# One decoder layer on 8 cores: half of the down projection's columns by 7 block products for 8, scores' maximum taken with the mask, 1/sum applied by VectorE, and a new order of the work up to y

## The chip, the cores and the metric

One Trainium2 chip, a program on all 8 of its cores. Every core works on its own 256 tokens, and no core waits for another. The time is the device time of the slowest core in microseconds (us).

## What is computed

One layer for 2048 tokens of width 1024, in float32:

```python
xn = rms_norm(x, norm_mix); proj = xn @ w_in            # 1024 x 1792: q, k, v, conv h/b/c, memory q
attn = sliding_window_attention(q, k, v, sinks)         # 8 heads, window 128, q and k normed by head
conv = b_gate * (conv_w3(c_gate * h) + conv_b)          # 256 channels
mem  = memory_cross_attention(q_m, rms_norm(mem), ...)  # 4 heads, 256 memory tokens
x = x + concat(rms_norm(attn), rms_norm(conv), rms_norm(mem)) @ w_out
xn = rms_norm(x, norm_ffn)
return x + (silu(xn @ w_gate) * (xn @ w_up)) @ w_down   # hidden 2816
```

## The kernel before, in words

Each core has two tiles of 128 tokens (`t` is 0 or 1; the halo tile before them serves the keys and the convolution). The matmuls keep float32's precision in three passes: an operand is split into a high part (ScalarE rounds it to fp32r, `high`, L812) and a low part (VectorE subtracts, `low`, L1126), and `three_passes` (L154 to L156) adds high·high, high·low and low·high into one PSUM bank.

All weights come as 46 pieces of 128 x 2048 elements, 1 MB each, on SyncE's queue. Four raw slots and three split slots hold them: piece i+4 is loaded once `low(i)` has read its slot, and `high(i)` waits until PE has used piece i-3.

The order of each engine is written out by hand, and engines meet through semaphores. Up to about 117 us PE does the projections, the scores of 12 units of two heads (`scores`), the turning of their probabilities (`turn_probs`), values, and the output projection into x, which from then on is y. A unit's softmax goes from `maxima` (VectorE: mask added at L1210, maximum L1215, its negative L1216) to `exps` (ScalarE, L922), `invert` (VectorE, L1231), `scale_probs` (ScalarE, L933) and `turn_probs` (PE, L551). The query heads are normed by their 1/rms as the scalar of L1210; `refine` (POOL, L161 to L164) has sharpened that value by four small steps that wait for each other.

Then come 11 pairs (`PAIRS`) of 256 hidden columns. For pair p PE does `gate_up(p)`, 96 matmuls of 256 columns from two pieces, and then `down(p-1)`, 24 matmuls of 512 columns from one piece, into four banks that add up over all pairs. Between them VectorE and ScalarE make `hid_high` and `hid_low` of the pair and split the next three pieces. G and U of successive pairs use banks 4, 5 and 6, 7 in turn. After the last pair VectorE adds each bank to y (L1464), and SyncE stores it.

Of the kernel before, what the change touches and what calls it, by code (L numbers as in the profile page):

```python
# [7 lines left out]
F32 = mybir.dt.float32  # L8
# [6 lines left out]
P = 128  # L15
D = 1024
# [16 lines left out]
PAIRS = FF // (2 * P)  # L33
BANK = 512
# [103 lines left out]
def bank_uses():  # L138

    order = {b: [] for b in range(8)}  # L140
    order[0] = ["x1a", "a0", "qT0"] + [f"p{j}" for j in range(0, 12, 2)] + ["y0a", "ry", "d00"]
    order[1] = ["x1b", "q1", "qT1"] + [f"p{j}" for j in range(1, 12, 2)] + ["y0b", "d01"]
    order[2] = ["x2a", "m0a", "m1a", "kv0", "h1", "pv0", "pv1", "mpv0", "mpv1", "y1a", "d10"]
    order[3] = ["x2b", "m0b", "m1b", "kv1", "c1", "stat_conv", "stat_attn0", "stat_attn1", "stat_mem0", "stat_mem1", "y1b", "d11"]
    order[4] = ["x0a", "q2", "mqT"] + [f"s{j}" for j in range(0, 12, 2)] + ["attn10", "mem10"] + [f"G{p}" for p in range(1, PAIRS, 2)]
    order[5] = ["x0b", "rB"] + [f"s{j}" for j in range(1, 12, 2)] + ["attn11", "mem11"] + [f"U{p}" for p in range(1, PAIRS, 2)]
    order[6] = ["a1", "h0", "b0", "conv00", "conv01", "attn00", "mem00"] + [f"G{p}" for p in range(0, PAIRS, 2)]
    order[7] = ["a2", "kT", "c0", "kmT", "b1", "conv10", "conv11", "attn01", "mem01"] + [f"U{p}" for p in range(0, PAIRS, 2)]
    return order

# [28 lines left out]
def memory(nc, keep):  # L179
# [31 lines left out]
    m.pr = sb("probs", [P, HEADS + MEM_HEADS, KEYS + 1])  # L211

    o = overlay(nc, keep, [("proj_sq", [P, T, V0], F32), ("halo_sq", [P, P], F32)], [("mix_sq", [P, DC, TOK], F32)])
    m.psq, m.hsq, m.msq = o["proj_sq"], o["halo_sq"], o["mix_sq"]

# [30 lines left out]
def build(nc, d, out):  # L246
    with ExitStack() as ctx:
# [23 lines left out]
        s.k_normed, s.km_normed = sem("k_normed"), sem("km_normed")  # L271
        s.diag_ready = sem("diag_ready")
        s.max_ready, s.exp_ready, s.rcp_ready, s.probs_ready = sem("max_ready"), sem("exp_ready"), sem("rcp_ready"), sem("probs_ready")
        s.mix_folded, s.conv_ready, s.convl_ready, s.mix_squared = sem("mix_folded"), sem("conv_ready"), sem("convl_ready"), sem("mix_squared")
        s.yh_ready, s.yl_ready, s.ydiag_ready, s.yB_ready = sem("yh_ready"), sem("yl_ready"), sem("ydiag_ready"), sem("yB_ready")
        s.silu_ready, s.hid_ready = sem("silu_ready"), sem("hid_ready")
        s.hh_ready, s.hl_ready, s.y_final, s.stored = sem("hh_ready"), sem("hl_ready"), sem("y_final"), sem("stored")
# [52 lines left out]

        with nc.Block() as block:
            @block.sync
            def _(sp):
                def load(i):
                    if i >= RAW_SLOTS:

                        wait_split(sp, i - RAW_SLOTS)
                    sp.dma_start(m.raw[:, i % RAW_SLOTS, :], d["pieces"][i]).then_inc(s.raw_in[i % RAW_SLOTS], 16)
# [47 lines left out]
            def _(pe):  # L386
# [273 lines left out]
                def down(p, t):  # L660

                    i = down_piece(p)
                    if t == 0:
                        wait_split(pe, i)
                    pe.wait_ge(s.hl_ready, p + 1)
                    for n in range(2):
                        use = U[f"d{t}{n}"]
                        if p == 0:
                            pe.wait_ge(s.yl_ready, 4 * len(SPLIT_Y))
                            pe.wait_ge(s.yB_ready, 1)  # L670
                        for c in range(2):
                            at = slice(c * D + n * BANK, c * D + (n + 1) * BANK)
                            done = three_passes(pe, use[:, :], m.hh[:, p % 2, c, own(t)], m.hl[:, p % 2, c, own(t)],
# [930 lines left out]
```

## Time and profile before

| | |
|---|---|
| median of 3 runs | 313.54 us (312.41, 313.54 and 350.22) |
| the profiled execution | 312.23 us |
| its span on the slowest core (core 1) | 310.1 us |
| spans of the 8 cores | 308.5 to 310.1 us |
| granted TensorE clock | 0.998 to 1.000 on every core |

The profile is of one execution, on its slowest core. Its span is from the first to the last instruction; 2.1 us of the execution's time lie around it. The run of 350.22 us is one of a disturbed chip. Busy time of PE says little by itself: the records of successive matmuls overlap, so the distance from start to start is what one costs.

### The profile page before, as it was taken

How to read it: one execution, taken by the hardware profiler on the slowest of the kernel's cores; microseconds unless marked ns; L12 is line 12 of the kernel's file. 1: busy time of each engine (PE TensorE's matmuls, PEld its weight loads, DVE VectorE, ACT ScalarE, POOL GpSimd, SP SyncE). 2: the span in 40 equal slices, each digit the busy share in tenths (PEclk: the TensorE clock that was granted, in tenths of full speed). 3: DMA queues.
4: the chain of work that ended last, by engine and by line, in shares of the span. 5: the costliest groups of instructions: out<-in, count | busy, mean ns of one | idle time of the engine just before them, and what ended most of it. 6: DMA issues, size and time to landing. Idle time of an engine off the chain costs nothing.

```text
span 310.1 us, 4906 instructions; the slowest of 8 cores (308.5 to 310.1 us)
## 1 busy us (share of the span) xinstructions
PE 299.3 (97%) x1993; PEld 266.7 (86%) x1993; DVE 194.2 (63%) x248; ACT 169.0 (55%) x260; POOL 22.5 (7%) x67
## 2 busy tenths in 40 slices
PE   2999999999999999999999999999999999999995
PEld 2868887898777888998999989898989999998984
DVE  0659774988888479659365554547283655645443
ACT  1548978896897958475352443533433525335300
POOL 1000052013312220100000000000000000000000
PEclk9999999999999999999999999999999999999999
DMA  6999995564006161645746473554644464730003
GB/s 161 221 338 309 351 341 190 157 246 139 2 2 224 55 226 41 231 176 187 238 153 236 137 271 137 201 207 146 228 169 165 165 215 146 262 137 0 0 2 135
DMA packets 9382, 53.89 MB, mean 174 GB/s; under 512 B 1168, under 2 KB 1296, under 8 KB 3600
## 3 DMA queue, kind: packets, MB, share of 16 engines
q1 hardware_dynamic: 9360, 53.58, 50.6%
q8 instruction: 16, 0.26, 0.3%
q14 instruction: 6, 0.05, 0.0%
HBM read 52.52 MB, written 1.05 MB: 173 GB/s over the span
## 4 chain that ended last, share of the span: by engine, by line
PE 88%; DMA 4%; SPq 2%; ACT 2%; POOL 1%; issue 1%; DVE 0%; ACTq 0%; DVEq 0%
PE bank L154 26%; PE bank L155 26%; PE bank L156 26%; DMA weights_raw<-in_pieces 4%; PE bank L540 2%; PE bank L551 2%; PE bank L565 1%; PE bank L395 1%; SPq L353 1%; PE bank L428 1%; PE bank L432 1%; PE bank L430 1%; POOL rstd_km L164 1%; PE bank L578 1%; ACT probs L922 1%
## 5 line engine op out<-in xcount | busy, mean ns | idle before, releaser
L812 ACT ACTIVATE weights_high<-weights_raw 128x2048 fp32r<-128x2048 f32 x44 | 83.9, 1913 | 76.3 <-PE bank L156 76.0
L1126 DVE TENSOR_TENSOR weights_low<-weights_raw,weights_high 128x2048 fp32r<-128x2048 f32 x44 | 100.6, 2286 | 34.3 <-ACT weights_high L812 34.3
L154 PE MATMUL bank<-y_high,weights_high 128*128 128x256 f32 x352 | 99.2, 282 | 0.0
L156 PE MATMUL bank<-y_high,weights_low 128*128 128x256 f32 x352 | 98.9, 281 | 0.0
L155 PE MATMUL bank<-y_low,weights_high 128*128 128x256 f32 x352 | 98.9, 281 | 0.0
L154 PEld LDWEIGHTS bank<-y_high,weights_high 128*128 128x128 f32 x352 | 66.3, 188 | 0.7 <-issue 0.3
L155 PEld LDWEIGHTS bank<-y_low,weights_high 128*128 128x128 f32 x352 | 66.3, 188 | 0.4
L156 PEld LDWEIGHTS bank<-y_high,weights_low 128*128 128x128 f32 x352 | 66.3, 188 | 0.0
L155 PE MATMUL bank<-weights_low,hid_high 128*128 128x512 f32 x88 | 34.8, 395 | 0.0
L156 PE MATMUL bank<-weights_high,hid_low 128*128 128x512 f32 x88 | 34.8, 395 | 0.0
L154 PE MATMUL bank<-weights_high,hid_high 128*128 128x512 f32 x88 | 34.8, 395 | 0.0
L1321 DVE TENSOR_TENSOR silu_gate<-bank,rstd_row 128x512 f32<-128x512 f32 x11 | 7.6, 690 | 38.9 <-PE bank L156 38.0
L156 PEld LDWEIGHTS bank<-weights_high,hid_low 128*128 128x128 f32 x88 | 16.5, 187 | 4.0
L154 PEld LDWEIGHTS bank<-weights_high,hid_high 128*128 128x128 f32 x88 | 16.5, 188 | 3.6
L155 PEld LDWEIGHTS bank<-weights_low,hid_high 128*128 128x128 f32 x88 | 16.5, 188 | 3.5
L979 ACT ACTIVATE silu_gate<-silu_gate 128x512 f32<-128x512 f32 x11 | 7.0, 633 | 15.5 <-DVE silu_gate L1321 15.5
L154 PE MATMUL bank<-x_high,weights_high 128*128 128x258 f32 (+1 forms) x48 | 14.0, 292 | 0.0
L154 PE MATMUL bank<-weights_high,mix_high 128*128 128x512 f32 x32 | 13.5, 423 | 0.0
L155 PE MATMUL bank<-x_low,weights_high 128*128 128x258 f32 (+1 forms) x48 | 13.5, 282 | 0.0
L156 PE MATMUL bank<-x_high,weights_low 128*128 128x258 f32 (+1 forms) x48 | 13.5, 282 | 0.0
L156 PE MATMUL bank<-weights_high,mix_low 128*128 128x512 f32 x32 | 12.6, 395 | 0.0
L155 PE MATMUL bank<-weights_low,mix_high 128*128 128x512 f32 x32 | 12.6, 394 | 0.0
(209 smaller groups left out, 419.3 us busy)
## 6 DMA issues: line engine op xcount, KB each, us to landing
weights_raw<-in_pieces SPq DMA_DIRECT2D x44, 1024.0 KB, 5.4
weights_raw<-in_pieces SPq DMA_DIRECT2D x8, 256.0 KB, 10.0
mask<-in_masks SPq DMA_DIRECT2D x1, 1536.0 KB, 17.0
mem_rows<-in_mem SPq DMA_DIRECT2D x2, 512.0 KB, 14.1
out<-x_then_y SPq DMA_DIRECT2D x4, 256.0 KB, 2.2
x_then_y<-in_x SPq DMA_DIRECT2D x2, 256.0 KB, 4.6
x_then_y<-in_x SPq DMA_DIRECT2D x1, 512.0 KB, 9.5
halo_rows<-in_x SPq DMA_DIRECT2D x1, 512.0 KB, 10.8
```

Source lines behind the costliest of these rows:

```text
L154: pe.matmul(out, sh, mh, start=start, stop=False)
L155: pe.matmul(out, sh, ml, start=False, stop=False)
L156: return pe.matmul(out, sl, mh, start=False, stop=stop)
L164: return pool.tensor_tensor(z, z, t, ALU.mult)
L353: sp.dma_start(m.raw[:, i, part], d["pieces"][i][:, part]).then_inc(s.chunk_in[i][c], 16)
L395: last = pe.transpose(use[:, c * P:(c + 1) * P], of[:, (at + c) * P:(at + c + 1) * P], m.ident[:, :])
L540: done = pe.matmul(use[:, n * KEYS:(n + 1) * KEYS], q, keys, start=True, stop=True)
L551: last = pe.transpose(use[:, (2 * b + n) * P:(2 * b + n + 1) * P], m.pr[:, unit_slots(u) + n, b * P:(b + 1) * P], m.ident[:, :])
L812: act.activation(weights(m.wh, i), m.raw[:, i % RAW_SLOTS, :], ACT.Copy).then_inc(s.high_ready, 1)
L979: act.activation(m.sg[:, :, :], m.sg[:, :, :], ACT.Silu).then_inc(s.silu_ready, 1)
L1126: dve.tensor_tensor(weights(m.wl, i), m.raw[:, i % RAW_SLOTS, :], weights(m.wh, i), ALU.subtract).then_inc(s.low_ready, 1)
L1321: dve.tensor_tensor(m.sg[:, :, :], by_token(use[:, :]), row(), ALU.mult).then_inc(use.emptied, 1)
```

## The change

**Down projection.** For the first 9 pairs (`BY_SEVEN`) the left 512 of the 1024 output columns are computed as the product of a 2 x 2 block matrix (two token tiles by two hidden chunks) and another (two hidden chunks by two halves of 256 columns) with 7 block products for 8. It needs four sums of weight blocks (`sum_weights`), four of hidden blocks (`sum_hidden`), their high and low parts, and, once, 12 additions of the seven accumulated products to y (`add_products`). The right 512 columns are done as before. The products take four banks, so that G and U of all pairs but pair 1 use banks 6 and 7. The raw slot of a down piece comes free only when its sums have been made.

**Up to y.** The query heads are multiplied by 1/rms on POOL before they are turned; the mask is added and the row's maximum taken by one operation; VectorE multiplies by 1/sum, right after it has inverted the sum. PE's, ScalarE's, VectorE's and POOL's orders up to y are new.

```diff
+BY_SEVEN = PAIRS - 2
+HALF_BANK = 256
-    order[6] = [..., "mem00"] + [f"G{p}" for p in range(0, PAIRS, 2)]
+    order[6] = [..., "mem00"] + [f"G{p}" for p in range(PAIRS) if p != 1]
+SEVEN = ["m12", "m12", "m34", "m34", "m56", "m56", "m7"]
...
+        def sum_weights(engine, steps, p):
+            i = down_piece(p)
+            engine.wait_ge(s.raw_in[i % RAW_SLOTS], raw_count(i))
...
+            steps.then_wait(engine.tensor_tensor(t1, b12, b11, ALU.subtract))
+            steps.then_wait(engine.tensor_tensor(t2, b22, t1, ALU.subtract))
+            engine.tensor_tensor(t3, b22, b12, ALU.subtract)
+            engine.tensor_tensor(t4, b21, t2, ALU.subtract).then_inc(s.w_summed, 1)
+        def sum_hidden(engine, steps, p):
+            engine.wait_ge(s.hid_ready, p + 1)
...
+            steps.then_wait(engine.tensor_tensor(s1, a21, a22, ALU.add))
+            steps.then_wait(engine.tensor_tensor(s2, s1, a11, ALU.subtract))
+            engine.tensor_tensor(s3, a11, a21, ALU.subtract)
+            engine.tensor_tensor(s4, a12, s2, ALU.subtract).then_inc(s.h_summed, 1)
 # SyncE, load(i)
                         wait_split(sp, i - RAW_SLOTS)
+                        if i - RAW_SLOTS in [down_piece(p) for p in range(BY_SEVEN)]:
+                            sp.wait_ge(s.w_summed, ...)
 # PE
+                def down_by_seven(p):
+                    wait_split(pe, i)
+                    pe.wait_ge(s.hl_ready, p + 1)
+                    if p == 0:
+                        U["d01"].wait_free(pe)
+                    down_bank(p, 0, 1)
+                    pe.wait_ge(s.hsl_ready, p + 1)
+                    pe.wait_ge(s.wsl_ready, p + 1)
+                    factors_of = [(a(0, 0), b(0, 0)), (a(0, 1), b(1, 0)), (sa(3), b(1, 1)), (a(1, 1), sb(3)),
+                                  (sa(0), sb(0)), (sa(1), sb(1)), (sa(2), sb(2))]
+                    for k, (of_h, of_w) in enumerate(factors_of):
+                        use, right = U[SEVEN[k]], k % 2
+                        done = three_passes(pe, use[:, right * HALF_BANK:(right + 1) * HALF_BANK], ...)
...
+                    if p == 0:
+                        U["d11"].wait_free(pe)
+                    down_bank(p, 1, 1).then_inc(s.piece_used, 1)
-                    U[f"q{t + 1}"].wait_read(pe)
+                    pe.wait_ge(s.q_normed, t + 1)
 # ScalarE: scale_probs is gone; new are
+                def high_h_sums(p):
+                    act.wait_ge(s.h_summed, p + 1)
+                    act.activation(m.hsh[:, :, :], m.hs[:, :, :], ACT.Copy).then_inc(s.hsh_ready, 1)
+                def high_w_sums(p):
+                    act.wait_ge(s.w_summed, p + 1)
+                    act.activation(m.wsh[:, :, :], m.ws[:, :, :], ACT.Copy).then_inc(s.wsh_ready, 1)
                         if i < PIECES:
                             high(i)
+                    if p - 1 < BY_SEVEN:
+                        high_h_sums(p - 1)
+                        high_w_sums(p - 1)
                     silu(p)
 # VectorE, maxima and invert
-                            last = dve.scalar_tensor_tensor(out=m.pr[...], in0=use[...], scalar=r, in1=mask, op0=ALU.mult, op1=ALU.add)
+                            last = dve.tensor_tensor_reduce(out=m.pr[...], in0=use[...],
+                                                            in1=mask, scale=1.0, scalar=MASKED, op0=ALU.add, op1=ALU.max,
+                                                            accum_out=m.mx[:, h + n:h + n + 1])
-                        steps.then_wait(dve.tensor_reduce(m.mx[:, h:h + 2], m.pr[:, h:h + 2, 0:KEYS], AX_X, ALU.max))
-                    dve.reciprocal(m.rr[:, h:h + 2], m.rs[:, h:h + 2]).then_inc(s.rcp_ready, 1)
+                    steps.then_wait(dve.reciprocal(m.rr[:, h:h + 2], m.rs[:, h:h + 2]))
+                    for n in range(2):
+                        last = dve.tensor_scalar(m.pr[:, h + n, 0:KEYS], m.pr[:, h + n, 0:KEYS], m.rr[:, h + n:h + n + 1], None, ALU.mult)
+                    last.then_inc(s.probs_ready, 1)
 # POOL
                 refine("q")
+                normed_q(0)
+                normed_q(1)
                 refine("xm")
...
                 refine("y")
+                sum_weights(pool, steps, 0)
+                sum_hidden(pool, steps, 0)
```

`take_kv(0)` on ScalarE (the copy of `mem_kv` that `refine("xm")` must precede) stood behind the queries' copy `take_qT(0)`; it now stands ahead of it, and PE's first `scores` come after all of `project_mem`.

What this makes of three places of the program follows. First PE, in the down projection of one pair: before, the first 6 of 24 rows that differ only in their banks (0 to 3).

```order
L154 MATMUL bank0<-weights_high,hid_high 128x512
L155 MATMUL bank0<-weights_low,hid_high 128x512
L156 MATMUL bank0<-weights_high,hid_low 128x512
L154 MATMUL bank0<-weights_high,hid_high 128x512
L155 MATMUL bank0<-weights_low,hid_high 128x512
L156 MATMUL bank0<-weights_high,hid_low 128x512
```

Now, from the last pass of the right half of tile 0 to the fifth product (`h_sums` and `w_sums` are the sums of hidden and of weight blocks):

```order
L161 MATMUL bank4<-weights_high,hid_low 128x512
L159 MATMUL bank0<-weights_high,hid_high 128x256
L160 MATMUL bank0<-weights_low,hid_high 128x256
L161 MATMUL bank0<-weights_high,hid_low 128x256
L159 MATMUL bank0<-weights_high,hid_high 128x256
L160 MATMUL bank0<-weights_low,hid_high 128x256
L161 MATMUL bank0<-weights_high,hid_low 128x256
L159 MATMUL bank1<-weights_high,h_sums_high 128x256
L160 MATMUL bank1<-weights_low,h_sums_high 128x256
L161 MATMUL bank1<-weights_high,h_sums_low 128x256
L159 MATMUL bank1<-w_sums_high,hid_high 128x256
```

12 matmuls of 512 columns stay (6 ahead, 6 behind), and 21 of 256 columns stand where 12 of 512 stood.

Second VectorE, in one turn of the loop over pairs, before:

```order
L1126 TENSOR_TENSOR weights_low<-weights_raw,weights_high 128x2048
L1321 TENSOR_TENSOR silu_gate<-bank,rstd_row 128x512
L1126 TENSOR_TENSOR weights_low<-weights_raw,weights_high 128x2048
L1326 TENSOR_TENSOR up_scaled<-bank,rstd_row 128x512
L1331 TENSOR_TENSOR hidden<-up_scaled,silu_gate 128x512
L1126 TENSOR_TENSOR weights_low<-weights_raw,weights_high 128x2048
L1335 TENSOR_TENSOR hid_low<-hidden,hid_high 128x512
```

The same turn now, up to the first of the four sums of hidden blocks (three more of them, a piece and `hid_low` follow):

```order
L1210 TENSOR_TENSOR weights_low<-weights_raw,weights_high 128x2048
L353 TENSOR_TENSOR w_sums<-weights_raw 128x256
L354 TENSOR_TENSOR w_sums<-weights_raw,w_sums 128x256
L355 TENSOR_TENSOR w_sums<-weights_raw 128x256
L356 TENSOR_TENSOR w_sums<-weights_raw,w_sums 128x256
L1422 TENSOR_TENSOR h_sums_low<-h_sums,h_sums_high 128x512
L1407 TENSOR_TENSOR silu_gate<-bank,rstd_row 128x512
L1426 TENSOR_TENSOR w_sums_low<-w_sums,w_sums_high 128x1024
L1210 TENSOR_TENSOR weights_low<-weights_raw,weights_high 128x2048
L1412 TENSOR_TENSOR up_scaled<-bank,rstd_row 128x512
L1418 TENSOR_TENSOR hidden<-up_scaled,silu_gate 128x512
L365 TENSOR_TENSOR h_sums<-hidden 128x128
```

Ten instructions of VectorE are new in each turn.

Third POOL, where it sharpens the queries' and the memory's 1/rms; before:

```order
L164 TENSOR_TENSOR rstd_q<-rstd_q,log_q 128x24
L161 TENSOR_TENSOR log_xm<-rstd_xm 128x2
L162 TENSOR_TENSOR log_xm<-log_xm,mean_sq_xm 128x2
L163 TENSOR_TENSOR log_xm<-cols,log_xm 128x2
L164 TENSOR_TENSOR rstd_xm<-rstd_xm,log_xm 128x2
```

And now:

```order
L169 TENSOR_TENSOR rstd_q<-rstd_q,log_q 128x24
L1610 TENSOR_TENSOR proj<-proj,rstd_q 128x512 x2
L166 TENSOR_TENSOR log_xm<-rstd_xm 128x2
L167 TENSOR_TENSOR log_xm<-log_xm,mean_sq_xm 128x2
L168 TENSOR_TENSOR log_xm<-cols,log_xm 128x2
L169 TENSOR_TENSOR rstd_xm<-rstd_xm,log_xm 128x2
```

Two multiplications of 128 x 512 stand ahead of the memory's chain. On VectorE two whole pieces (`low(6)` and `low(7)`) have moved at the same time from behind the first maxima to ahead of them.

## Rows read from the trace of the kernel before

**Rows 1.** The page: busy times by engine, granted clock by slice, and the chain.

```profile
PE 299.3 (97%) x1993; PEld 266.7 (86%) x1993; DVE 194.2 (63%) x248; ACT 169.0 (55%) x260; POOL 22.5 (7%) x67
...
PEclk9999999999999999999999999999999999999999
...
PE 88%; DMA 4%; SPq 2%; ACT 2%; POOL 1%; issue 1%; DVE 0%; ACTq 0%; DVEq 0%
```

**Rows 2.** Waits of PE: engine line waited for: us, times, longest.

```profile
PE bank L395 <- DMA x_then_y<-in_x: 6.0, 1, 6.0
...
PE bank L395 <- DVE x_then_y L1291: 0.5, 1, 0.5
PE bank L505 <- POOL mem_kv L1479: 0.3, 1, 0.3
```

**Rows 3.** Timeline of PE over one pair: start us, length us, instruction.

```profile
199.40 0.28 PE L154 MATMUL bank<-y_high,weights_high 128*128 128x256 f32 x1
...
210.64 0.28 PE L156 MATMUL bank<-y_high,weights_low 128*128 128x256 f32 x1
210.76 0.39 PE L154 MATMUL bank<-weights_high,hid_high 128*128 128x512 f32 x1
...
216.36 0.28 PE L154 MATMUL bank<-y_high,weights_high 128*128 128x256 f32 x1
```

**Rows 4.** Timeline of VectorE over another pair.

```profile
157.24 0.69 DVE L1321 TENSOR_TENSOR silu_gate<-bank,rstd_row 128x512 f32<-128x512 f32 x1 [4.22 <-PE bank L156]
157.85 2.28 DVE L1126 TENSOR_TENSOR weights_low<-weights_raw,weights_high 128x2048 fp32r<-128x2048 f32 x1
...
174.21 0.69 DVE L1321 TENSOR_TENSOR silu_gate<-bank,rstd_row 128x512 f32<-128x512 f32 x1 [4.22 <-PE bank L156]
```

**Rows 5.** Timeline of ScalarE over the same pair.

```profile
161.97 0.61 ACT L985 ACTIVATE hid_high<-hidden 128x512 fp32r<-128x512 f32 x1
```

**Rows 6.** VectorE by groups and form: count, busy us, mean ns, idle before.

```profile
L1210 DVE SCALAR_TENSOR_TENSOR probs<-bank,rstd_q,mask 128x256 f32<-128x256 f32 x16 | 7.0, 476 | 5.2 <-PE bank L540 5.0 <-DVE conv_out L1265 0.2
...
L1215 DVE TENSOR_REDUCE row_max<-probs 128x2 f32<-128x512 f32 x8 | 5.5, 686 | 0.3
...
L1265 DVE TENSOR_TENSOR conv_out<-bank,conv_sum 128x256 f32<-128x256 f32 x2 | 0.8, 424 | 0.8 <-PE bank L156 0.7
...
L1251 DVE TENSOR_SCALAR conv_sum<-conv_u,cols 128x256 f32<-128x256 f32 x2 | 0.6, 339 | 0.0
```

**Rows 7.** Timeline of POOL: a multiplication, first and last step of a chain, a last step, two multiplications.

```profile
43.15 0.40 POOL L1479 TENSOR_TENSOR halo_kv<-halo_kv,rstd_k 128x128 f32<-128x128 f32 x1
...
48.82 0.23 POOL L161 TENSOR_TENSOR log_q<-rstd_q 128x24 f32<-128x24 f32 x1 [4.56 <-ACT rstd_q L852]
...
49.75 0.23 POOL L164 TENSOR_TENSOR rstd_q<-rstd_q,log_q 128x24 f32<-128x24 f32 x1
...
68.83 2.16 POOL L164 TENSOR_TENSOR rstd_km<-rstd_km,log_km 128x8 f32<-128x8 f32 x1
71.07 1.18 POOL L1479 TENSOR_TENSOR mem_kv<-mem_kv,rstd_km 128x256 f32<-128x256 f32 x2
```

**Rows 8.** Timeline of VectorE beside the last two of them.

```profile
68.65 2.28 DVE L1126 TENSOR_TENSOR weights_low<-weights_raw,weights_high 128x2048 fp32r<-128x2048 f32 x1
70.85 0.87 DVE L1210 SCALAR_TENSOR_TENSOR probs<-bank,rstd_q,mask 128x256 f32<-128x256 f32 x2
```

**Rows 9.** Timeline of ScalarE ahead of pieces 6 and 7.

```profile
44.46 1.06 ACT L829 ACTIVATE probs<-mem_rows 128x1024 f32<-128x1024 f32 x1
...
46.60 0.18 ACT L829 ACTIVATION_READ_ACCUMULATOR probs<-mem_rows 128x1 f32 x1
...
48.98 3.70 ACT L812 ACTIVATE weights_high<-weights_raw 128x2048 fp32r<-128x2048 f32 x2
```

**Rows 10.** Timeline of PE, the first matmuls behind transposes and small float32 ones.

```profile
46.75 0.48 PE L154 MATMUL bank<-weights_high,mem_high 128*128 128x512 f32 x1
47.07 0.40 PE L155 MATMUL bank<-weights_low,mem_high 128*128 128x512 f32 x1
```

More of the change, by code:

```diff
@@ L658, in y_rstd_row, with down_bank @@
                     last.then_inc(use.filled, 1)
[L660 to L664, printed above, removed]
-                    pe.wait_ge(s.hl_ready, p + 1)
[L666 to L673, printed above, removed]
-                                                weights(m.wh, i)[:, at], weights(m.wl, i)[:, at],
-                                                p == 0 and c == 0, p == PAIRS - 1 and c == 1)
-                        if p == PAIRS - 1:
-                            done.then_inc(use.filled, 1)
-                    if p < PAIRS - 1 and t == T - 1:
-                        done.then_inc(s.piece_used, 1)
+                def down_bank(p, t, n):
+                    i, use = down_piece(p), U[f"d{t}{n}"]
+                    first = 0 if n else BY_SEVEN
+                    for c in range(2):
+                        at = slice(c * D + n * BANK, c * D + (n + 1) * BANK)
+                        done = three_passes(pe, use[:, :], m.hh[:, p % 2, c, own(t)], m.hl[:, p % 2, c, own(t)],
+                                            weights(m.wh, i)[:, at], weights(m.wl, i)[:, at],
+                                            p == first and c == 0, p == PAIRS - 1 and c == 1)
+                    if p == PAIRS - 1:
+                        done.then_inc(use.filled, 1)
+                    return done
@@ L721, in _ @@
                 project_q(3, 1)
+                rstd_row()
+                project_mem(4, 0)
+                project_mem(4, 1)
+                project_mem(5, 0)
+                turn_k()
+                conv_toks, own_toks = slice(P - HIST, SLOTS * P), slice(P, SLOTS * P)
                 turn_q(0)
-                project_mem(4, 0)
+                turn_q(1)
                 turn_mq()
-                turn_k()
-                rstd_row()
-                project_mem(4, 1)
-                conv_toks, own_toks = slice(P - HIST, SLOTS * P), slice(P, SLOTS * P)
+                project_mem(5, 1)
@@ L797, in _ @@
                                 gate_up(p, half, which, k)
-                    for t in range(T):
-                        down(p - 1, t)
-                for t in range(T):
-                    down(PAIRS - 1, t)
+                    if p - 1 < BY_SEVEN:
+                        down_by_seven(p - 1)
+                    else:
+                        down(p - 1)
+                down(PAIRS - 1)
             @block.scalar
@@ L1400, in _ @@
                 low_conv()
-                invert(6)
+                invert(5)
                 group_means("conv")
-                low_mix("pv0", range(0, 4), 0, "attn0")
-                invert(7)
                 maxima(8)
@@ L1407, in _ @@
                 add("conv", 0, 0, None)
+                invert(6)
+                invert(7)
+                low_mix("pv0", range(0, 4), 0, "attn0")
+                invert(8)
+                invert(9)
                 add("conv", 1, 0, None)
+                low(10)
+                group_means("attn0")
                 add("conv", 0, 1, None)
-                group_means("attn0")
-                low(10)
-                invert(8)
-                add("conv", 1, 1, None)
-                invert(9)
-                low(11)
                 maxima(10)
@@ L1455, in _ @@
                     hidden(p)
+                    if p < BY_SEVEN:
+                        sum_hidden(dve, steps, p)
                     if 3 * p + 16 < PIECES:
```

266 lines of the change are left out of this document (167 added, 99 removed).

## Prediction

> **What bounds the kernel now.** I read the page first. PE is busy for 97% of the span, the chain that ended last runs through it for 88%, and its granted clock is at the upper of its two levels (2.4 GHz) in every slice [rows 1]. Then PE's waits: once the first tokens are in, the longest are 0.5 and 0.3 us [rows 2]. So PE's own work is the bound, and the change can win only by giving PE less of it, or lose by making PE wait. What PE's work costs is seen in the distances between starts, since the lengths overlap. In one pair 96 matmuls of 256 columns take from 199.40 to 210.76, which is 0.1183 us each, and 24 of 512 columns from 210.76 to 216.36, 0.2333 us each [rows 3]. A matmul of half the width costs half: twice 0.1183 is only 0.003 above 0.2333. Between the two kinds no time is lost (210.64 to 210.76).
>
> **The seven products.** In a pair 12 matmuls of 512 columns go (2.800 us) and 21 of 256 come (21 x 0.1183 = 2.485 us). PE is given 0.315 us back in each of 9 pairs, 2.84 us in all. One eighth of the products of half the columns is a small part of a pair of 16.97 us, from one scaling of G to the next [rows 4], which becomes 16.65.
>
> The Trainium skill speaks against this: "TensorE: Matmul & The Clock Gate", "Back-to-back issue gap", gives a sustained spacing of 131 ns at 512 columns and 81 ns at 128. An estimate between them puts 256 columns at about 98 ns, so that 21 x 98 = 2.06 us would replace 12 x 131 = 1.57 us, and the seven products would cost 4.4 us over 9 pairs. The trace does not agree for these operands: its spacings are 118 and 233 ns.
>
> **What the sums cost the other engines.** VectorE gets ten new instructions in a turn. The nearest rows: 128x2048 with both inputs in SBUF takes 2.28 us, 128x512 takes 0.69 [rows 4], 128x256 takes 0.424 [rows 6]; so four weight sums are 4 x 0.42 plus two waits on itself, 1.75 us; four hidden sums of 128x128 are some 0.28 each, 1.1 us; the low parts are 0.65 (512 elements) and about 1.15 (1024). That is 4.65 us on top of three pieces (3 x 2.2), and four operations of 0.65, together 9.2: 13.9 of 16.65 us. ScalarE gets two high parts, 0.6 us [rows 5] and 1.06 us for 1024 elements [rows 9], and is far from full.
>
> Does it fit in time, not only in sum? I lay out a turn from the start of `gate_up(p)` at 0; PE is done with the first of its pieces at 5.7, has G at 8.5, U at 11.4, and the seven products begin at 12.8, behind the right half of tile 0. ScalarE: the down piece's high part 0 to 1.9, waits until 5.7 for a split slot, next piece to 7.6, high sums to 8.3 and 9.2. VectorE: the down piece 1.95 to 4.2, weight sums to 5.9, waits for ScalarE until 8.3, low hidden sums to 8.95, G scaled to 9.6, low weight sums to 10.8, a piece to 13.0, U and hidden to 14.4, hidden sums to 15.5, a piece to 17.7, `hid_low` to 18.3. The last is 1.7 into the next turn, whose first work is ready at 1.95. So the loop closes. PE needs the sums at 12.8 and has them at 10.8; it needs the next G piece at 16.65 and has it at 13.0; bank 6, now used by every G, is free at 9.6. VectorE has the wait from 5.9 to 8.3 in hand, about 2.5 us a turn: the cover that hides the sums. Were it gone, each further microsecond would be a microsecond of PE in some 8 turns.
>
> The first turn is tighter, since its sums are made late: on POOL for the weights, and its hidden sums stand between VectorE's big steps. Laid out in the same way from the old times, the low weight sums are ready about 0.65 us before PE asks, and banks 4 and 5 (G and U of pair 1, now wanted for the down projection) about 0.3 us before. I count nothing, and up to 1 us for the range. `add_products`, 12 x 0.42 = 5 us of VectorE at most, lies beside the last `gate_up` (11.4 us), from about 4.2 to 8.9; then come the last G and hidden parts, still ahead of PE. It costs nothing. The tail is unchanged.
>
> The raw slot of a down piece comes free at 5.9 instead of 4.2 in a turn; SyncE's next load, queued behind that wait, is wanted at 22.3. It is hidden.
>
> **The work up to y.** PE's matmuls are the same ones. There are about four fewer changes between fp32r matmuls and float32 transposes; each costs 0.09 us, the first start to start of 0.32 instead of 0.233 [rows 10], so 0.35 us are won. Of the waits, the 0.3 us on POOL's `mem_kv` (with its surroundings about 0.45) should go, as `turn_km` stands later; the 0.5 us on y before `turn_y` stays, since that order is the same. So the most that can be won here is about 0.8 us.
>
> Against it stands the new place of the queries' norm. What the trace shows of POOL: a step of 8 elements took 2.16 us, where one of 24 elements took 0.23 elsewhere, from 68.83 to 70.99, while VectorE subtracted a piece from 68.65 to 70.93 [rows 7, 8]. POOL does not get through beneath `low`. In the changed order ScalarE has done the memory's squares by 46.75 [rows 9], the roots of q and xm by 47.5, and its two pieces then end at 49.35 and 51.2, as it no longer waits for kT and mqT. VectorE, with no maxima to do yet, subtracts both: 49.4 to 51.7 and on. POOL's chain for q begins at 47.3 and takes 1.15 us (48.82 to 49.98 in the old one [rows 7]); the two multiplications of 128x512 are some 0.97 us each (0.40 at 128 columns and 0.59 at 256 [rows 7], continued). The first ends at 49.45. The second is caught by `low(6)`, or delays it; the memory's chain behind it is caught by `low(7)`, and ends near 56.0. On ScalarE `take_kv(0)` waits for that chain, and kT and qT(0) are queued behind it: qT is ready at about 57.75. PE, counted from the old 46.75 [rows 10] with three `project_mem` (12 x 0.2333 = 2.80 each), `turn_q(1)` and one more change of kind, would begin its first scores at 55.9. So PE waits there about 1.8 us, of it perhaps 0.65 already at `turn_q(1)`.
>
> Behind that place I followed the softmax unit by unit. A unit of maxima cost 0.88 + 0.69 + 0.16 us less overlap, 1.71. The fused operation is not in the trace. From below it is the 0.424 us of a plain sum of bank and mask, from above the sum of the two it replaces, 0.476 + 0.343 [rows 6]. I take 0.5 with the reading of its result, as it is nearest to L1210 (same bank, mask and output): 1.2 us a unit, 0.5 less. The multiplication by 1/sum is 0.339 us at most in VectorE [rows 6]; an `invert` becomes 0.75 us instead of 0.1. In sum VectorE has 8 x 0.5 less and 12 x 0.65 more, ScalarE loses 12 x 0.9 us. With these PE finds the first probabilities about 0.2 us late and the rest in time, and comes to `turn_y` about 1.0 us later than before. The terms say much the same: 1.8 + 0.2 - 0.45 - 0.35 = 1.2. I take the 1.0 that the laid order gives. At the upper price each window unit takes 0.6 us more, and with four units in a row ahead of the probabilities PE wants, about 2.5 us more would show.
>
> **The sum**, against the profiled execution of 312.2 us (span 310.1): 312.2 - 2.84 + 1.0 = 310.4 us. That execution is 1.3 us below the median of the runs shown.
>
> **The rivals.**
> - POOL gets through. If the chains for q and xm end as they would alone (near 51.6), PE waits for nothing new: 312.2 - 2.84 - 0.8 = 308.6. For it: a POOL multiplication may go ahead of `low(6)`, they are ready within 0.1 us of each other. Against it: the memory's chain has four steps with waits between, so that one of VectorE's pieces catches it either way.
> - The fused maximum is dear. Price 0.82 for 0.5: 310.4 + 2.5 = 312.9, no gain.
> - Slower: VectorE becomes the bound of the pairs. Place: between the wait at 5.9 and `hid_low`; point from which it decides: 2.5 us more in a turn than the 4.65 I count, that is, the new instructions taking over one and a half times their rows. If they took twice (9.3), each of 8 turns would gain 2.1 us: 310.4 + 17 = 327. For it: eight short operations, four of them waiting for the one before. Against it: all have rows of their kind.
> - The seven products give nothing. The point from which they do is 2.800/21 = 0.133 us a matmul; at that, 313.2. For it: operands now come from six tiles. Against it: 96 matmuls of that shape in every pair run at 0.118. By the Trainium skill's figures above (the same section on the issue gap) it would be 312.2 + 4.4 + 1.0 = 317.6.
>
> **How the numbers follow.** Forecast 0.47; POOL gets through 0.24; dear maximum, or other waits of 2 to 3 us up to y, 0.17; VectorE the bound 0.06; no gain from the products 0.06. The predicted time is 310.4. The range goes from the first rival to the second, with 0.3 us for the medians' own scatter: 308.3 to 313.2. Against a measurement that tells about 2% (6.2 us) from no change, faster needs under 306.2, which no case gives: 0.02. Slower comes from VectorE as the bound and a little of the products: 0.06. Within 2% is the rest, 0.92.
>
> **What would show it.** In the pairs: starts of the gate matmuls 16.65 us apart instead of 16.97, no PE wait on `w_sums_low`, VectorE about 84% busy with a wait left in each turn. Up to y: a PE wait of about 1.8 us ahead of the first scores, POOL steps of about 2 us beneath the two pieces near 50 to 55 us, PE at `turn_y` near 116.8 instead of 115.8. I am wrong if PE waits in every pair, if the 256-column matmuls of the sums lie further apart than 0.12 us, or if the work up to y ends before 115 us or after 119.

## The result, and the profile after

| | before | after |
|---|---|---|
| median of 13 runs each | 313.40 us | 311.88 us |
| ratio, with its 95% interval | | 0.9932 (0.9904 to 0.9960) |
| profiled execution | 312.23 us | 310.84 us |
| span of its slowest core (core 1 in both) | 310.1 us | 309.0 us |

The kernel is about 2 us faster: less than 2%, but an interval that excludes no change. (Disturbed runs count in the medians but not in the ratios: here 329.79 and 335.79 us of after and 350.22 of before, below one of before at 331.96, two of e2 at 346.30 and 348.36, and one of e8 at 351.32, whose time is that of its other run.) The page of the kernel after, with the rows that answer to [rows 1]:

```profile
PE 296.4 (96%) x2074; PEld 269.4 (87%) x2074; DVE 236.6 (77%) x374; ACT 174.4 (56%) x254; POOL 32.7 (11%) x77
...
PE 90%; DMA 3%; POOL 3%; ACT 2%; issue 1%; SPq 1%; DVE 0%; ACTq 0%; DVEq 0%
```

VectorE has 42 us more work, PE 81 more matmuls and 3 us less work, and the chain still runs through PE. POOL's share of the chain has grown from 1% to 3%. PE's waits (engine, line, what was waited for, us, times, longest) say where:

```profile
PE bank L436 <- DMA x_then_y<-in_x: 4.1, 1, 4.1
PE bank L469 <- ACT weights_high L906: 3.2, 1, 3.2
PE bank L581 <- ACT kT L972: 1.0, 1, 1.0
PE bank L436 <- POOL proj L1610: 0.6, 1, 0.6
PE bank L436 <- DVE x_then_y L1377: 0.5, 1, 0.5
```

The first two are the arrival of the first tokens and pieces. The next two are new: 1.0 us just before the first scores and 0.6 at `turn_q(1)`, the turning of the second tile's queries ahead of them. The wait on POOL's `mem_kv` of [rows 2] is gone, and none is on the sums of the seven products.

To see where the time went, the span is cut at five starts on PE. They are the same on all eight cores within 0.1 us, so one execution measures each stretch well, far better than the total, which also holds the first data's arrival (the q projection ends between 39.5 and 43.3 us by core and execution; on core 1 at 42.14 before and 43.25 after):

| us | end of the q projection to first scores | the same to `turn_y` | `turn_y` to first down matmul | first down matmul to the end of the last |
|---|---|---|---|---|
| before | 7.57 | 73.65 | 27.14 | 163.84 |
| after | 15.55 | 74.53 | 27.15 | 160.71 |

The work up to y lost 0.88 us and the pairs won 3.13: 2.25 us in all. On core 1 the later end of the q projection takes 1.11 of it back: 310.1 + 1.11 - 2.25 = 308.96, the span of 309.0. (The first scores come 8 us later mostly because the changed order puts other work ahead of them; the column is for comparing orders that are alike.)

The 1.11 us of core 1 are no cost of the change: e4 and e5 below run the same program up to there and end the q projection at 40.19 to 42.31 on their cores. On core 1 of after PE had waited 3.17 us for the first high part, and from 12.8 to 15.8 us its granted clock was 0.50, the lower of its two levels (1.2 GHz). Six matmuls of 512 columns took 2.73 us there (12.89 to 15.62), where six at 0.2333 take 1.40.

**The seven products in the trace.** PE in the middle of a pair of the kernel after, to be held against [rows 3]:

```profile
211.23 0.28 PE L161 MATMUL bank<-y_high,weights_low 128*128 128x256 f32 x1
211.35 0.39 PE L159 MATMUL bank<-weights_high,hid_high 128*128 128x512 f32 x1
...
212.75 0.28 PE L159 MATMUL bank<-weights_high,hid_high 128*128 128x256 f32 x1
...
213.45 0.28 PE L159 MATMUL bank<-weights_high,h_sums_high 128*128 128x256 f32 x1
...
213.81 0.28 PE L159 MATMUL bank<-w_sums_high,hid_high 128*128 128x256 f32 x1
...
215.22 0.40 PE L159 MATMUL bank<-weights_high,hid_high 128*128 128x512 f32 x1
```

The 21 matmuls take from 212.75 to 215.22: 2.47 us, 0.1176 each. Other pairs show 2.43, 0.1157 each. Six tiles as operands, two halves of a bank and the changes of width cost nothing that the starts show. The gate matmuls of successive pairs start 16.58 and 16.64 us apart in turn, 16.61 on average, against 16.96.

**VectorE's turn**, to be held against [rows 4]:

```profile
218.83 2.29 DVE L1210 TENSOR_TENSOR weights_low<-weights_raw,weights_high 128x2048 fp32r<-128x2048 f32 x1 [0.50 <-ACT weights_high L900]
221.04 0.42 DVE L353 TENSOR_TENSOR w_sums<-weights_raw 128x256 f32<-128x256 f32 x1
...
222.29 0.42 DVE L356 TENSOR_TENSOR w_sums<-weights_raw,w_sums 128x256 f32<-128x256 f32 x1
225.03 0.69 DVE L1422 TENSOR_TENSOR h_sums_low<-h_sums,h_sums_high 128x512 fp32r<-128x512 f32 x1 [2.31 <-ACT h_sums_high L1072]
...
226.24 1.22 DVE L1426 TENSOR_TENSOR w_sums_low<-w_sums,w_sums_high 128x1024 fp32r<-128x1024 f32 x1
```

The waits left in a turn are 2.31 and 0.50 us; VectorE is busy for the other 13.8 of 16.61 us, 83%. The low weight sums end at 227.46; PE begins `down_by_seven` at 227.98 with the right half, and the seven products six matmuls of 0.2333 later, at 229.38, 1.9 us after the sums.

**Ahead of the first scores.** POOL and, beside it, VectorE and ScalarE:

```profile
49.43 0.24 POOL L169 TENSOR_TENSOR rstd_q<-rstd_q,log_q 128x24 f32<-128x24 f32 x1
49.75 4.09 POOL L1610 TENSOR_TENSOR proj<-proj,rstd_q 128x512 f32<-128x512 f32 x2
53.80 2.24 POOL L166 TENSOR_TENSOR log_xm<-rstd_xm 128x2 f32<-128x2 f32 x1
...
56.66 0.20 POOL L169 TENSOR_TENSOR rstd_xm<-rstd_xm,log_xm 128x2 f32<-128x2 f32 x1
```

```profile
50.59 5.40 DVE L1210 TENSOR_TENSOR weights_low<-weights_raw,weights_high 128x2048 fp32r<-128x2048 f32 x2 [2.33 <-ACT weights_high L900]
```

```profile
56.95 0.69 ACT L986 ACTIVATE mem_kv<-bank,rstd_xm 128x512 f32<-128x512 f32 x1 [1.18 <-POOL rstd_xm L169]
57.54 0.57 ACT L972 ACTIVATE kT<-bank,cols 128x384 f32<-128x384 f32 x1
58.00 0.69 ACT L972 ACTIVATE qT<-bank,q_gains_scaled 128x512 f32<-128x512 f32 x1
```

An element-wise step of two elements takes 2.24 us on POOL, and VectorE's two subtractions 5.40 us where two take 4.49 elsewhere. Taken one by one, the second multiplication and the second piece are the long ones:

```profile
50.59 2.35 DVE L1210 TENSOR_TENSOR weights_low<-weights_raw,weights_high 128x2048 fp32r<-128x2048 f32 x1 [2.33 <-ACT weights_high L900]
50.75 3.09 POOL L1610 TENSOR_TENSOR proj<-proj,rstd_q 128x512 f32<-128x512 f32 x1
52.86 3.13 DVE L1210 TENSOR_TENSOR weights_low<-weights_raw,weights_high 128x2048 fp32r<-128x2048 f32 x1
```

The first piece, the second multiplication, the second piece and the chain's first step end at 52.94, 53.84, 55.99 and 56.04. Each long one ends about its own length (1.03 or 2.28 us) behind the one before it, as if it had only begun there; the tiny step ends with the second piece. PE's two waits are the result: `turn_q(1)` for the second multiplication (0.65), the first scores for qT, queued on ScalarE behind the memory's chain (1.00).

### The profile page after: what moved, and what is told of

Same layout as the page of the kernel before. It is cut to its first block, busy times and chain, and to the rows that moved or that the text cites. A ratio compares the mean times of both kernels' runs of the same rounds, so it can differ in the third digit from the quotient of the medians.

```text
span 309.0 us, 5257 instructions; the slowest of 8 cores (306.7 to 309.0 us)
## 1 busy us (share of the span) xinstructions
PE 296.4 (96%) x2074; PEld 269.4 (87%) x2074; DVE 236.6 (77%) x374; ACT 174.4 (56%) x254; POOL 32.7 (11%) x77
## 4 chain that ended last, share of the span: by engine, by line
PE 90%; DMA 3%; POOL 3%; ACT 2%; issue 1%; SPq 1%; DVE 0%; ACTq 0%; DVEq 0%
PE bank L159 26%; PE bank L160 25%; PE bank L161 25%; DMA weights_raw<-in_pieces 3%; PE bank L581 2%; PE bank L592 2%; PE bank L469 2%; PE bank L471 2%; PE bank L473 2%; PE bank L436 2%; POOL proj L1610 1%; PE bank L606 1%; POOL log_xm L166 1%; ACT probs L917 1%; PE bank L619 1%
## 5 line engine op out<-in xcount | busy, mean ns | idle before, releaser
L159 PE MATMUL bank<-weights_high,hid_high 128*128 128x512 f32 (+1 forms) x70 | 25.6, 366 | 0.0
L160 PE MATMUL bank<-weights_low,hid_high 128*128 128x512 f32 (+1 forms) x70 | 25.6, 365 | 0.0
L161 PE MATMUL bank<-weights_high,hid_low 128*128 128x512 f32 (+1 forms) x70 | 25.5, 365 | 0.0
L1422 DVE TENSOR_TENSOR h_sums_low<-h_sums,h_sums_high 128x512 fp32r<-128x512 f32 x9 | 6.2, 693 | 17.9 <-ACT h_sums_high L1072 17.9
L161 PEld LDWEIGHTS bank<-weights_high,hid_low 128*128 128x128 f32 x70 | 13.1, 187 | 2.4
L159 PEld LDWEIGHTS bank<-weights_high,hid_high 128*128 128x128 f32 x70 | 13.2, 188 | 1.9
L160 PEld LDWEIGHTS bank<-weights_low,hid_high 128*128 128x128 f32 x70 | 13.2, 188 | 1.9
L1066 ACT ACTIVATE hid_high<-hidden 128x512 fp32r<-128x512 f32 x11 | 7.0, 633 | 12.6 <-DVE hidden L1418 12.6
L159 PE MATMUL bank<-x_high,weights_high 128*128 128x258 f32 (+1 forms) x48 | 13.8, 289 | 0.0
L1227 DVE TENSOR_TENSOR mem_kv<-bank,cols 128x512 f32<-128x512 f32 x10 | 6.7, 685 | 7.9 <-DMA cols<-in_cols 5.8
L469 PE MATMUL bank<-weights_high,x_high 128*128 128x512 f32 (+1 forms) x24 | 9.6, 401 | 3.2 <-ACT weights_high L906 3.2
```

The lines of the kernel that those rows point to most:

```text
L159: pe.matmul(out, sh, mh, start=start, stop=False)
L160: pe.matmul(out, sh, ml, start=False, stop=False)
L161: return pe.matmul(out, sl, mh, start=False, stop=stop)
L469: pe.matmul(out, sh, mh, start=(i == 0 and c == 0), stop=False)
L1066: act.activation(m.hh[:, p % 2, :, :], m.hid[:, :, :], ACT.Copy).then_inc(s.hh_ready, 1)
L1227: dve.tensor_tensor(m.kv[:, b, :].rearrange("p (c q) -> p c q", c=4), use[:, :].rearrange("p (c q) -> p c q", c=4), by, ALU.mult).then_inc ...
```

## The experiments

Runs e1 to e4 share one set of 17 runs of the kernel before (median 312.50 us), e5 to e8 another one of a single run (311.76 us). The row of after has the median of the result above, whose kernel before had 313.40 us. The stretches, measured as above:

| us | to first scores | to `turn_y` | first down to last | us of the run, or median |
|---|---|---|---|---|
| before | 7.57 | 73.65 | 163.84 | 312.50 |
| after | 15.55 | 74.53 | 160.71 | 311.88 |
| e1, down projection alone | 7.57 | 73.66 | 160.71 | 309.18 |
| e2, work up to y alone | 15.55 | 74.53 | 163.83 | 313.16 |
| e3, two pieces held back | 13.61 | 72.58 | 160.71 | 308.34 |
| e4, 4 idle operations a turn | 15.55 | 74.52 | 160.71 | 309.78 |
| e5, 8 idle operations a turn | 15.55 | 74.52 | 165.83 | 315.14 |
| e6, maximum not fused | 15.55 | 76.99 | 160.71 | 311.75 |
| e7, queries not scaled by POOL | 13.61 | 75.88 | 160.71 | 311.34 |
| e8, 1/sum on ScalarE | 15.54 | 81.74 | 160.71 | 317.73 |

The totals of e4 to e8 are of one execution each, and the arrival of the first data scatters them by some 2 us, so the stretches tell more.

**e1: the down projection alone.** The kernel after with all of the work up to y as before, for instance on PE and VectorE:

```diff
 def turn_q(t):
-    pe.wait_ge(s.q_normed, t + 1)
+    U[f"q{t + 1}"].wait_read(pe)
...
-    steps.then_wait(dve.reciprocal(m.rr[:, h:h + 2], m.rs[:, h:h + 2]))
+    dve.reciprocal(m.rr[:, h:h + 2], m.rs[:, h:h + 2]).then_inc(s.rcp_ready, 1)
```

> The seven products alone: the changed down projection, its sums and its banks, with the old work up to y (queries scaled with the mask, separate maximum, 1/sum by ScalarE, old order). Times on the slowest core, against the kernel before. My theory (the two parts add): from the first down matmul to the last 160.7 us instead of 163.8, and from the end of the q projection to turn_y 73.65 us as before, so 3.1 us faster, ratio about 0.990. Rival 'the parts hide each other': the shorter pairs only pay with the new order, and this gains under 2 us. Rival 'VectorE is the bound of the pairs': the pairs are longer than 16.9 us.

Measured: 309.18 us, ratio 0.9892 (0.9871 to 0.9912); the pairs 3.13 us shorter, the rest as before to 0.01. PE's old wait is there again:

```profile
PE bank L546 <- POOL mem_kv L1627: 0.3, 1, 0.3
```

The whole gain of the pairs is the seven products', and it needs nothing of the new order.

**e2: the work up to y alone.** The kernel after with the down projection as before:

```diff
-    if p - 1 < BY_SEVEN:
-        down_by_seven(p - 1)
-    else:
-        down(p - 1)
+    for t in range(T):
+        down(p - 1, t)
```

> The work up to y as changed, with the old down projection. My theory: end of the q projection to turn_y 74.5 us instead of 73.65, of it a later start of the first scores (15.55 us after the q projection, with 8.5 us more of other work ahead of them than before), the pairs as before (163.8 us): 0.9 us slower, ratio about 1.003. Rival 'the new order is worth something': not slower than before, and the seven products alone bring only 2 us.

Measured: 313.16 us, ratio 1.0019 (1.0004 to 1.0034), +0.88 us up to `turn_y`. The new order, the fused maximum and the new places of the two norms together lose a little.

**e3: VectorE's two pieces held back** until the memory's chain is done, one line:

```diff
     mean("xm", D)
+    dve.wait_ge(s.newton_done, root("xm"))
     low(6)
     low(7)
```

> The changed kernel with one more wait and nothing else: VectorE begins to subtract pieces 6 and 7 only when POOL has finished the memory's 1/rms. My theory (POOL is locked out while VectorE subtracts a piece): POOL's two multiplications of the queries and its memory chain run through in about 3.5 us instead of 7, the first scores start about 13.8 us after the q projection instead of 15.55, turn_y comes at 72.8 us instead of 74.5, and the kernel is 1.7 us faster than the changed one: ratio to the kernel before about 0.988. Rival 'POOL is slow by itself at 128x512 (2 us each)': the multiplications take 4 us here too, the pieces end 3 us later, and the kernel is as slow as the changed one or 1 to 3 us slower. Rival 'the wait moves': scores start earlier, but the later pieces hold up conv_channels, turn_y within 0.3 us of 74.5.

Measured: 308.34 us, ratio 0.9870 (0.9849 to 0.9891). POOL and VectorE then:

```profile
48.56 2.05 POOL L1611 TENSOR_TENSOR proj<-proj,rstd_q 128x512 f32<-128x512 f32 x2
50.57 0.19 POOL L166 TENSOR_TENSOR log_xm<-rstd_xm 128x2 f32<-128x2 f32 x1
...
51.39 0.19 POOL L169 TENSOR_TENSOR rstd_xm<-rstd_xm,log_xm 128x2 f32<-128x2 f32 x1
```

```profile
51.62 4.49 DVE L1210 TENSOR_TENSOR weights_low<-weights_raw,weights_high 128x2048 fp32r<-128x2048 f32 x2 [4.54 <-POOL rstd_xm L169]
56.83 0.42 DVE L1293 CUSTOM_DVE_ANT_1 probs<-bank,mask 128x256 f32<-128x256 f32 x1 [0.72 <-PE bank L581]
```

Two multiplications take 2.05 us for 4.09, a step of two elements 0.19 for 2.24, two pieces 4.49 for 5.40, and both new waits of PE are gone. VectorE starts its pieces later and loses nothing: it waits for the scores' bank afterwards. The line is worth 1.95 us at `turn_y`, and this kernel is faster than before and after. Against before the new order now wins 1.07 us.

**e4 and e5: VectorE loaded in the pairs.** The kernel after with four, then eight, additional operations in each of eight turns, whose result nothing uses:

```diff
     if 0 < p - 1 < BY_SEVEN:
         sum_weights(dve, steps, p - 1)
+        for _ in range(8):
+            steps.then_wait(dve.tensor_tensor(m.ps[:, 0, :], m.yB, m.yB, ALU.subtract))
```

> The changed kernel with 4 idle VectorE operations of 128x256 (0.45 us each, 1.8 us in all) behind the weight sums in each of 8 turns; they compute nothing that is used. My theory (VectorE has 2.3 us of waiting on ScalarE at this place and 0.5 at another, 2.8 in a turn): no PE wait, from the first down matmul to the last 160.7 us as in the changed kernel. Rival 'VectorE is already the bound': every microsecond shows, 8 x 1.8 = 14 us longer.

> The kernel after, with eight VectorE operations (128x256, two SBUF inputs, their result used by nothing) in each of the eight turns after the first, where e4 had four. By the rows of e4 one takes about 0.45 us, so this adds 3.6 us a turn. Theory (VectorE's turn has only the waits of 2.31 + 0.50 = 2.81 us in hand, and PE's seven products stand 1.9 us behind what they need): each turn is 0.8 us too long; 8 x 0.8 = 6.4 us, less the 1.9 us of lead, gives first down matmul to last matmul end of about 165.2 us (160.7 in the kernel after), and pairs that reach about 17.4 us after the third turn. Rival (the waits of VectorE are no real cover, since its waiting instruction is bound by ScalarE's turn, and the pair is paced by something else): either e4 would have shown a loss already, or here nothing comes before 4.65 us, the margin of the block by the timeline of before, and the time stays 160.7. A result near 160.7 would say that the 2.81 us understate what is in hand.

Measured: with four nothing moves, 16.61 us a pair. VectorE's waits of e4, in which 1.6 of the 2.3 us in front of the hidden sums are gone:

```profile
DVE h_sums_low L1422 <- ACT h_sums_high L1072: 4.7, 7, 0.7
```

In the kernel after that row reads 17.9 us in 8 waits of up to 2.3. With eight the row is gone, seven waits stand on PE instead, and the pairs behind the first loaded turn are 17.32 us apart:

```profile
PE bank L159 <- DVE w_sums_low L1426: 3.4, 7, 0.5
```

The stretch is 165.83 us, 5.1 more. The excess per turn is 17.32 - 16.61 = 0.71 us. Of the 3.6 us added (3.63 in its timeline) about 2.9 were hidden: the 2.31 + 0.50 of the timeline, within about 0.1. The waits of VectorE are its cover, and the rival by which they are not has fallen.

The stretch is 0.6 us longer than the expectation had it. That one took PE's lead of 1.9 us off eight equal excesses. In the trace the first loaded turn uses the lead up by itself (its low weight sums end 1.9 us later than in the kernel after, counted from the first down matmul), and seven turns of 0.71 us, 4.97 in all, follow in full.

**e6: the maximum not fused**, the mask added and the maximum reduced by two kinds of instruction:

```diff
-    last = dve.tensor_tensor_reduce(out=..., in0=..., in1=mask, scale=1.0, scalar=MASKED, op0=ALU.add, op1=ALU.max, accum_out=...)
+    last = dve.tensor_tensor(..., ..., mask, ALU.add)
...
+steps.then_wait(dve.tensor_reduce(m.mx[:, h:h + 2], m.pr[:, h:h + 2, 0:KEYS], AX_X, ALU.max))
```

> The kernel after, with the maximum taken by a reduction of its own behind the mask additions, as one unit of two 128x256 blocks; the scaled queries (POOL) and the new order stay. Per window unit VectorE should then take about 1.7 us where the fused one takes 0.89 (the unit of before was 1.71). Theory: the first probabilities are ready about 0.7 us ahead of PE's transposes of them in the kernel after (63.3 against 63.99), so two dearer units push them about 0.9 us past it; end of the q projection to first scores stays 15.55, to the transposes of y 75.4 to 76.5 (74.53 in the kernel after). Rival (what the fused maximum saves is beside other work): 74.5.

Measured: `turn_y` at 76.99, 2.46 us later. First the unit of the kernel after, then that of e6:

```profile
59.92 0.42 DVE L1293 CUSTOM_DVE_ANT_1 probs<-bank,mask 128x256 f32<-128x256 f32 x1 [3.94 <-PE bank L581]
60.27 0.08 DVE L1293 DVE_READ_ACCUMULATOR2_ANT row_max<- 128x1 f32 x1
60.27 0.42 DVE L1293 CUSTOM_DVE_ANT_1 probs<-bank,mask 128x256 f32<-128x256 f32 x1
...
60.74 0.16 DVE L1299 SCALAR_TENSOR_TENSOR neg_max<-row_max,neg_sink 128x2 f32<-128x2 f32 x1
60.81 0.42 DVE L1293 CUSTOM_DVE_ANT_1 probs<-bank,mask 128x256 f32<-128x256 f32 x1
```

```profile
58.20 0.76 DVE L1293 TENSOR_TENSOR probs<-bank,mask 128x256 f32<-128x256 f32 x2 [3.94 <-PE bank L581]
59.00 0.69 DVE L1297 TENSOR_REDUCE row_max<-probs 128x2 f32<-128x512 f32 x1
59.72 0.16 DVE L1298 SCALAR_TENSOR_TENSOR neg_max<-row_max,neg_sink 128x2 f32<-128x2 f32 x1
59.80 0.75 DVE L1293 TENSOR_TENSOR probs<-bank,mask 128x256 f32<-128x256 f32 x2
```

A unit takes 0.89 us fused (59.92 to 60.81) and 1.60 apart (58.20 to 59.80). The 0.7 us a unit show on PE at two kinds of place, as the rows with a wait in its timeline tell, the first probabilities and the first memory scores:

```profile
63.04 0.66 PE L592 MATMUL bank<-ident,probs 128*128 128x128 f32 x4 [0.70 <-DVE probs L1315]
...
85.37 1.13 PE L581 MATMUL bank<-mem_kT,mem_qT 64*128 64x256 f32 x8 [0.90 <-DVE probs L1293]
```

The two hold 1.6 of the 2.46 us; the rest is in steps of 0.1 to 0.3 us that the timeline gives no wait for. The expectation named only the first place; the time lies 0.5 us over its range.

**e7: the queries' norm back with the mask**, so no multiplications on POOL, and a unit that takes 1.71 us as before:

```diff
-    pe.wait_ge(s.q_normed, t + 1)
+    U[f"q{t + 1}"].wait_read(pe)
...
-    normed_q(0)
-    normed_q(1)
```

> The kernel after, with the queries' 1/rms multiplied in as the mask is added, as before, and so no 128x512 multiplications on POOL and a maximum of its own; the order of the work on PE is the new one, and the transposes of q wait only for the square to have read them. Theory (the first scores are late because POOL's two multiplications and VectorE's two weight pieces lock each other out and hold up the chain to 1/rms of the memory): without the multiplications that chain runs early, and end of the q projection to first scores is 13.6 to 14.0 us as in e3 (15.55 in the kernel after), while the units of the maximum cost about 0.8 us more each, so that the transposes of y come 73.5 to 75 us behind the q projection. Rival (the new order of PE alone makes the scores late): first scores at 15.5 here too.

Measured: first scores at 13.61, as in e3, with the new order of PE in place. So that order doesn't make them late; POOL's multiplications, in the way of the memory's chain, do. VectorE's two pieces have their 4.49 us again and the chain runs through ahead of them:

```profile
49.36 0.19 POOL L169 TENSOR_TENSOR rstd_xm<-rstd_xm,log_xm 128x2 f32<-128x2 f32 x1
```

```profile
49.51 4.49 DVE L1210 TENSOR_TENSOR weights_low<-weights_raw,weights_high 128x2048 fp32r<-128x2048 f32 x2 [2.33 <-ACT weights_high L900]
```

What the dearer units then cost, 75.88 - 72.58 = 3.30 us against e3, is 0.9 over the expected range, and the reason is that of e6: PE waits also before the first memory scores, 1.1 us there and 1.3 in two waits on probabilities.

**e8: 1/sum multiplied by ScalarE**, as before, two copies with a scale for each unit, put behind the exponentials where the engines' orders allow it:

```diff
-    last = dve.tensor_scalar(m.pr[:, h + n, 0:KEYS], m.pr[:, h + n, 0:KEYS], m.rr[:, h + n:h + n + 1], None, ALU.mult)
+    last = act.activation(m.pr[:, h + n, 0:KEYS], m.pr[:, h + n, 0:KEYS], ACT.Copy, scale=m.rr[:, h + n:h + n + 1])
```

> The kernel after, with the multiplication by 1/sum on ScalarE as before (two 128x256 copies with a scale, some 0.45 us apart, for each unit), placed behind the next exponentials. Theory: VectorE gains 0.6 us a unit, ScalarE loses 0.9 and stands behind two exponentials, so the first probabilities come at about 64.0 to 64.3 where PE reads them at 63.99, and ScalarE's weight pieces 8 and 9 move back by 1 to 2 us; end of the q projection to the transposes of y 74.6 to 75.5 (74.53 in the kernel after), first scores unchanged at 15.55. Rival (ScalarE has the time; VectorE is what is tight in this stage): 74.0 to 74.4.

Measured: `turn_y` at 81.74 on six cores (1.6 and 1.9 us more on cores 0 and 7, whose granted clock was 0.988 and 0.989): 7.2 us lost, far outside the expectation. The first probabilities cost under 0.2 us, as expected. The larger part of the loss stands between 84 and 97 us. There ScalarE's scaling waits for VectorE's reciprocals (0.60 us at 84.16, 1.01 us at 88.92), and PE for ScalarE (core 3):

```profile
93.16 1.11 PE L592 MATMUL bank<-ident,probs 128*128 128x128 f32 x8 [2.61 <-ACT probs_turned L1032]
94.74 1.13 PE L581 MATMUL bank<-mem_kT,mem_qT 64*128 64x256 f32 x8 [0.47 <-ACT probs L1013]
96.96 1.94 PE L606 MATMUL bank<-probs_turned,proj 128*64 128x512 f32 x8 [1.09 <-ACT probs_turned L1032]
```

These three waits hold 4.2 of the 7.2 us. A fourth, of 1.5 us, is for the scaled probabilities themselves:

```profile
113.67 0.66 PE L592 MATMUL bank<-ident,probs 128*128 128x128 f32 x4 [1.48 <-ACT probs L1021]
```

This is one placement, and says that the new order has no room for it, not what the move is worth by itself. That stays open.

## Why the prediction was right, step by step

The forecast was 310.4 us against a profiled execution of 312.2, that is 1.8 less. Measured were 2.25 less in the stretches, and about 2.1 less by the ratio (0.0068 of 313.4). Both terms had the right sign and place, and both were a little pessimistic. Two smaller steps missed, the price of the fused maximum and the 0.2 us on the first probabilities; neither decided the time.

- **The seven products:** priced at -2.84, measured -3.13 (e1). The step's mechanism held; the mis-sized term is the pair: 0.35 us and not 0.315. The difference is in the 21 matmuls: five of the nine blocks take 2.47 us and four 2.43, on average 2.45 against 2.485, and nine times 2.80 - 2.453 is 3.12. The Trainium skill's spacings ("TensorE: Matmul & The Clock Gate", "Back-to-back issue gap"), by which it would have cost 4.4 us, don't agree with the trace of after either.
- **VectorE's cover:** 2.5 us in hand predicted, 2.81 in the timeline and 2.9 by the doses of e4 and e5. PE needed the sums 2.0 us after they were ready by the layout, 1.9 in the trace. VectorE as the bound of the pairs, the slower rival, decides at +2.5 us by the prediction and at about +2.9 by the runs. VectorE was busy for 13.8 us of a turn where 13.9 were counted, so it did not come about.
- **The first turn:** 0.65 us of margin on the low weight sums predicted. In the trace they end at 145.55 and the seven products begin at 146.30: 0.75. The 0.3 us on banks 4 and 5 held too, as PE has no wait there. `add_products` was hidden, as said: in every run with seven products, e5 apart, the stretch of the pairs is 160.71 us, and PE's waits of the kernel after show none on the sums of products.
- **Ahead of the first scores:** the layout had the second multiplication caught by `low(6)`, the chain by `low(7)`, the chain's end at 56.0 and the scores at 57.75. Counted from the end of the q projection (42.14 before) that is 13.9 and 15.6 us; measured were 13.6 and 15.55. PE's waits, 1.8 with 0.65 of them at `turn_q(1)`, were 1.65 with 0.65 by the list; from start to start, against e3, the place at `turn_q(1)` costs 0.81 and the first scores 1.07. e3 and e7 take the cause away in two ways, and both give 13.61. The first rival, POOL getting through, priced -0.8 against before up to y, didn't happen; e3 makes it happen and measures -1.07.
- **The rest up to y:** the net was predicted at +1.0 and came out at +0.88: 1.95 lost where POOL and VectorE hold each other up, for which 1.8 were counted, and 1.07 won, where the terms had 0.8 less 0.2 for the first probabilities. Those 0.2 us were not lost: PE has no wait there. `turn_y` was forecast near 116.8 us and began at 117.76, of which 1.11 are the later end of the q projection.
- **The fused maximum:** 0.5 us was the price taken, between bounds of 0.424 and 0.82. Start to start the operation and its read take 0.35 (59.92 to 60.27), below the lower bound: a length in the timeline of 0.42 overlaps the next, a lesson that the prediction drew for PE and not for VectorE. A unit is 0.89 and not 1.2 us, which is also why the 0.2 us on the first probabilities were not lost. The second rival, a dear fused maximum, therefore did not come about. Its size, 2.5 us for a unit 0.6 dearer, agrees with e6, 2.46 us for a unit 0.7 dearer, but partly by luck. The prediction put all of it ahead of one set of probabilities, with four units in a row. In e6 the first probabilities lose 0.77 us and the first memory scores another 0.96. The multiplication by 1/sum was priced 0.75 a unit with its reciprocal; 62.49 to 63.22 in the trace is 0.73.

The range of 308.3 to 313.2 held the time; its lower end rested on the case that e3 built, predicted at 308.6 and measured at 308.34 us.

## What to carry to other kernels

When work moves to an engine that shares a resource with another, lay out both engines' instructions side by side over the stretch, and find what is queued behind the one that loses: here 2.05 us of multiplications held up a chain of four tiny steps, and through it PE. One wait that lets the short, urgent chain pass ahead of long, patient work was worth more (1.95 us) than the rest of the new order (1.07). Load an engine's presumed idle time with idle operations before trusting it as cover: two doses gave its size here within about 0.1 us.

## What the runs showed of the hardware

- POOL made next to no progress while VectorE subtracted one SBUF tile from another: a POOL step of two elements took 2.24 us beneath a piece and 0.19 without, and VectorE paid too, 5.40 us for 4.49. The long instructions alternate as wholes: the second multiplication takes 3.09 us, to 0.90 behind the end of the first piece, and the second piece 3.13 us, to 2.15 behind the end of that multiplication. Of the 0.91 us that VectorE lost, 0.07 are in the first piece (2.35 us for 2.28) and the rest in the second. The prediction had seen the first half of this in [rows 7, 8], not the second, that VectorE waits as well. The Trainium skill, "SBUF — State Buffer", section "SBUF: two separate sides", calls the pair of ports that the two engines share an exclusive lock, held for a whole instruction, and names VectorE operations with two SBUF inputs; the traces of after, e3 and e7 agree.
- The fused operation on a bank and a mask (128x256) costs 0.35 us from start to start with its read included. Two of them took 0.77 to the end of the second (59.92 to 60.69), where two plain sums of bank and mask took 0.76 (e6). The maximum comes for almost nothing.
- After a wait of 3.17 us PE's granted clock on core 1 of the kernel after was 0.50 for about 3 us, and matmuls of 512 columns started 0.42 to 0.60 us apart instead of 0.2333.
